# One kernel, two layers: a new order of the work outside the expert loops

**Profile.** One profiled execution on the slowest core, in us unless ns is written; L12 is line 12 of the kernel. 1 busy time (PEld: TensorE's weight loads), 2 busy tenths in 40 slices (PEclk: granted clock), 3 DMA queues, 4 the chain that ended last, 5 costly groups with the idle time before them and its releaser, 6 DMA issues. The chain is left out here.

```text
span 1861.6 us, 25672 instructions
## 1 busy us (share of the span) xinstructions
PE 1597.9 (86%) x7836; PEld 1176.8 (63%) x7836; DVE 1400.4 (75%) x1944; ACT 1190.0 (64%) x1552; POOL 533.8 (29%) x517
## 2 busy tenths in 40 slices
PE   6757999999999999948889885899999998989991
PEld 6745766666666666626778774576666665666660
DVE  5665888888888888846567566589888887888873
ACT  3325877888878788830254332588887877878770
POOL 1353323333332333111000035333333332323212
PEclk9688999999999999978889978899999999999996
DMA  6546999999999999952020234699999999999973
GB/s 230 181 156 189 366 362 368 365 365 363 353 347 367 350 351 370 314 164 68 24 102 1 96 139 158 197 367 370 368 368 367 369 358 355 355 356 362 354 250 103
DMA packets 154832, 514.02 MB, mean 276 GB/s; under 512 B 28960, under 2 KB 30560, under 8 KB 154720
## 3 DMA queue, kind: packets, MB, share of 16 engines
q1 hardware_dynamic: 121344, 437.32, 62.8%
q0 software_dynamic: 33408, 75.73, 16.7%
HBM read 485.60 MB, written 61.47 MB: 294 GB/s over the span
## 5 line engine op out<-in xcount | busy, mean ns | idle before, releaser
L908 DVE TENSOR_TENSOR split<-raw,split 128x1024 fp32r<-128x1024 f32 x780 | 919.3, 1220 | 79.9 <-ACT split L652 76.8
L1285 PE MATMUL psum<-split,xT 128*96 128x512 f32 (+1 forms) x3648 | 897.0, 402 | 20.9 <-DVE xT L919 9.8
L652 ACT ACTIVATE split<-raw 128x1024 fp32r<-128x1024 f32 x780 | 785.0, 1054 | 131.0 <-DMA raw<-in_expert_w 122.1
L1285 PEld LDWEIGHTS psum<-split,xT 128*96 128x96 f32 (+1 forms) x3648 | 607.9, 170 | 261.8 <-DVE split L908 16.6
L1285 PE MATMUL psum<-split,hT 128*96 128x512 f32 (+1 forms) x1632 | 401.5, 395 | 12.2 <-DVE xn L942 8.9
L617 POOL DMA_INDIRECT sums<-xn,work x128 | 185.8, 1452 | 788.8 <-ACT xn L754 615.4
L1285 PEld LDWEIGHTS psum<-split,hT 128*96 128x96 f32 (+1 forms) x1632 | 267.3, 164 | 123.0 <-issue 9.7
L919 DVE TENSOR_TENSOR xT<-psum,xT 128x384 fp32r<-128x384 f32 (+1 forms) x280 | 146.3, 564 | 103.7 <-ACT xT L657 103.5
L657 ACT ACTIVATE xT<-psum 128x768 fp32r<-128x768 f32 (+1 forms) x140 | 115.7, 826 | 154.1 <-PE psum L1291 153.5
L754 ACT ACTIVATE xn<-psum,work 96x1024 f32<-96x1024 f32 x128 | 142.0, 1109 | 102.3 <-PE psum L1285 101.8
L594 POOL COPY work<-work 96x1 int32 (+1 forms) x128 | 147.1, 1149 | 12.8 <-DMA work<-table 12.7
(11 more groups left out here) (140 smaller groups left out, 1006.1 us busy)
## 6 DMA issues: line engine op xcount, KB each, us to landing
raw<-in_expert_w SPq DMA_DIRECT2D x768, 512.0 KB, 11.9
raw<-in_shared_w SPq DMA_DIRECT2D x12, 512.0 KB, 8.3
raw<-in_attn_wqkv SPq DMA_DIRECT2D x8, 768.0 KB, 6.9
rows<-work POOLq DMA_DIRECT2D x8, 512.0 KB, 5.7
sums<-xn SPq DMA_DIRECT2D x8, 512.0 KB, 6.8
xn<-sums POOLq DMA_DIRECT2D x8, 512.0 KB, 5.4
raw<-in_attn_wo SPq DMA_DIRECT2D x8, 512.0 KB, 4.4
xn<-in_x SPq DMA_DIRECT2D x4, 512.0 KB, 10.2
```

The lines of the kernel that those rows point to most:

```text
L652: act.activation(split_slot(slot)[:, 0, cols], raw_slot(slot)[:, cols], ACT.Copy).then_inc(S[l]["head"], 1)
L908: dve.tensor_tensor(w[:, 1, cols], raw_slot(slot)[:, cols], w[:, 0, cols].bitcast(F32), ALU.subtract).then_inc(S[l]["tail"], 1)
L1285: mm = pe.matmul(out_ap, stationary(a), moving(b), start=first and k == 0, stop=last and k == len(PASSES) - 1)
```

**Old kernel.**

| | before |
|---|---|
| median of 3 runs | 1865.26 us |
| profiled execution, its own time | 1863.28 us |
| its span | 1861.6 us |
| PE, DVE, ACT, POOL busy | 86%, 75%, 64%, 29% |
| 180 to 760 us (experts, layer 0) | DMA share 1.03 and 1.04, PE busy 545 us of 580 |
| 1150 to 1800 us (experts, layer 1) | DMA share 1.00, PE busy 591 us of 650 |
| 0 to 180 us (pooling, dense stage 0) | PE busy 124 us, DMA share 0.48 to 0.57 |
| 800 to 1150 us (end of layer 0, attention, dense stage 1) | PE busy 280 us, DMA share 0.00 to 0.52 |
| 1800 to 1862 us (end) | PE busy 20 us, DMA share 0.33 |

**Reference program.**

```python
for i in range(DEPTH):                       # DEPTH = 2, SEQ = 512, D_MODEL = 1024
    mix = pool_mixer(x) if i == 0 else swa_attention(x)
    x = layer_norm(ALPHA * x + mix, ln_gain[i, 0], ln_bias[i, 0])
    ff = moe(x)
    x = layer_norm(ALPHA * x + ff, ln_gain[i, 1], ln_bias[i, 1])

def moe(x):                                  # 64 experts, 8 of them for each token
    scores = sigmoid(x @ w_router)
    sel = scores + b_router                  # 8 groups of 8 experts, the best 4 groups stay
    exp_idx = top_k(where(group_mask, sel, -inf), 8)
    gate = 2.5 * scores[exp_idx] / sum(scores[exp_idx])
    routed = sum over the chosen e: gate_e * ((silu(x @ w1[e]) * (x @ w3[e])) @ w2[e])
    return routed + (silu(x @ ws1) * (x @ ws3)) @ ws2
```

**Patch.**

- The lists are loaded by SyncE's queue, in the middle of its weight loads, and the stores of the shared expert's tiles to `sums` stand around them.
- In layer 1 the first tile's router product, `choose` and the two order matrices are moved into the last steps of attention. In both layers `rank` and `put` of every tile come earlier in the order of TensorE and VectorE. In layer 0 the splits of the first two shared weights come later.
- The hidden tiles of the dense stage take turns in two buffers (`hT` and a part of `xT`).
- The residual and the bias of attention's projection are added ahead of the projection's end.
- GpSimd issues the read-back of `sums` inside the round, without a wait for TensorE's end; the last four QKV loads no longer wait for it, and six rather than four QKV weights are split on VectorE ahead of the first LayerNorm.
- The line `at_end()` runs only where an expert has more than 96 tokens.

```diff
+    hT_odd = xT[:, 1, 0, 0:2 * FC, :].rearrange("p (s j) t -> p s j t", s=2)
+    def hT_of(b):
+        return hT_odd if isinstance(b, int) and b % 2 else hT
     def raw_slot(slot):
...
-    def run_rounds(eng, l, one_round):
+    def run_rounds(eng, l, one_round, at_end=None):
...
                 eng.nop()
+            if at_end is not None:
+                at_end()
         eng.nop()
...
+        def load_lists(l, rnd):
+            if isinstance(rnd, int):
+                sp.wait_ge(S[l]["table"], 16 * TILES * TOP_K)
+            else:
+                for b in range(2):
+                    sp.wait_ge(s_scat[l][b], 16 * (EXPERTS // 2) * rnd)
+                sp.sem_inc(s_sp_waited, 1)
+            src = table[l].rearrange("(r b a) x -> r b a x", a=16, b=SPREAD)
+            for k in range(SPREAD):
+                sp.dma_start(lists[k:CAP:SPREAD].rearrange("p e k -> p (e k)"),
+                             src[bass.ds(rnd, 1), k].rearrange("r a x -> (r a) x")).then_inc(S[l]["lists"], 16)
         def store_sums(l, t):
...
                                 store_sums(l, 0)
+                                load_lists(l, 0)
+                                store_sums(l, 1)
                             elif n == 2 and u == 2:
-                                for t in range(1, TILES):
-                                    store_sums(l, t)
+                                store_sums(l, 2)
+                                store_sums(l, 3)
+                else:
+                    load_lists(l, rnd)
                 with sp.Fori(int(isinstance(rnd, int)), EXPERTS // 8) as q:
...
                 sp.wait_ge(once["split_over"], 1)
-                for t in range(TILES):
-                    sp.wait_ge(s_acc_in[0][t], 16)
             sp.dma_start(wqkv_raw[:, k, :], i["attn_wqkv"][0, k * P:(k + 1) * P, :]).then_inc(s_wqkv[k], 16)
...
+            if l == 0:
+                order_matrices(l)
             for t in range(TILES):
                 if l and t == TILES - 1:
+                    order_matrices(l)
                     store_rows(l, 0)
+                    store_rows(l, 1)
                 rstd(2 * l * TILES + t)
-            for t in range(l, TILES):
+            for t in range(2 * l, TILES):
                 store_rows(l, t)
...
                         entry[:, t, k, :], None).then_inc(S[l]["table"], 16)
-            pool.wait_ge(S[l]["table"], 16 * TILES * TOP_K)
-        def load_lists(l, rnd):
-            src = table[l].rearrange("(r b a) x -> r b a x", a=16, b=SPREAD)
-            for k in range(SPREAD):
-                pool.dma_start(lists[k:CAP:SPREAD].rearrange("p e k -> p (e k)"),
-                               src[bass.ds(rnd, 1), k].rearrange("r a x -> (r a) x")).then_inc(S[l]["lists"], 16)
-            pool.wait_ge(S[l]["lists"], 16 * SPREAD * (rnd + 1))
-            hold_waits()
...
             def one_round(rnd):
-                load_lists(l, rnd)
+                if not isinstance(rnd, int):
+                    for t in range(TILES):
+                        pool.wait_ge(s_acc_in[l][t], 16 * rnd)
+                pool.wait_ge(s["lists"], 16 * SPREAD * (rnd + 1))
+                hold_waits()
                 run_steps(pool, rnd, body)
                 for b in range(2):
                     pool.wait_ge(s_scat[l][b], 16 * (EXPERTS // 2) * (rnd + 1))
                 hold_waits()
-            run_rounds(pool, l, one_round)
-            pool.wait_ge(once["pe_idle"], l + 1)
-            for t in range(TILES):
-                pool.dma_start(xn[:, t, :], sums[l][t * P:(t + 1) * P, :]).then_inc(s_acc_in[l][t], 16)
+                for t in range(TILES):
+                    pool.dma_start(xn[:, t, :], sums[l][t * P:(t + 1) * P, :]).then_inc(s_acc_in[l][t], 16)
+                if not isinstance(rnd, int):
+                    for t in range(TILES):
+                        pool.wait_ge(s_acc_in[l][t], 16 * (rnd + 1))
+                    hold_waits()
+            run_rounds(pool, l, one_round, lambda: pool.sem_inc(s["over"], 1))
         for l in range(LAYERS):
             norms_and_rows(l)
-            order_matrices(l)
             fill_table(l)
...
                 elif l == 0:
-                    act.wait_ge(s_mix, TILES)
+                    act.wait_ge(s_mix, TILES - 1 + t)
                 act.activation(xp[t % 2].rearrange("p (c a) -> p c a", c=CHUNKS),
...
                 act.wait_ge(s_wo, TILES - 1)
-            ordered_rows(0)
-            ordered_rows(1)
-            head(0)
-            if l:
+            if l == 0:
+                ordered_rows(0)
+                for u in (1, 2):
+                    for piece in range(PIECES):
+                        matrix_head(0, u, 1, piece)
+                ordered_rows(1)
+                head(0)
+            else:
+                ordered_rows(0)
+                head(0)
                 router_head(1)
+                ordered_rows(1)
+                probabilities(0)
                 act.wait_ge(s_wo, TILES)
             head(1)
             ordered_rows(2)
+            if l == 0:
+                probabilities(0)
             head(2)
-            probabilities(0)
             ordered_rows(3)
...
             probabilities(3)
-            hidden_head(l, Step(0, 0), P)
+            tile_hidden_head(l, 0)
             dense_silu(1)
             first_expert(1)
             for t in range(1, TILES):
-                hidden_head(l, Step(0, t), P)
+                tile_hidden_head(l, t)
                 if t + 1 < TILES:
...
                     n = b.after(1)
+                    if n.at(1):
+                        act.wait_ge(s["m2"], TILES)
                     rows_head(s["xhead"], n, CAP, [(s["xTready"], n.times(1, 1)), (s["m1"], n.times(1, -1))])
...
                     matrix_head(0, 0, 1, piece)
-        for u in (1, 2):
-            for piece in range(PIECES):
-                matrix_head(0, u, 1, piece)
         dense(0)
...
             act.activation(wqkv[:, 0, k, :], wqkv_raw[:, k, :], ACT.Copy).then_inc(s_qhead, 1)
-            if n == CHUNKS // 2 - 1:
-                rows_head(s_axhead, 0, P, [(s_axT, 1)])
+        rows_head(s_axhead, 0, P, [(s_axT, 1)])
         for t in range(1, TILES):
...
                 dve.wait_ge(s_par, 16 * 2)
-            layer_norm(t)
+            norm_stats(t)
+            if t == TILES - 1:
+                rows_tail(S[0]["xhead"], 1, S[0]["xtail"], 0, P)
+            norm_apply(t)
...
                 router_tail(0)
-            if t == 2:
-                shared_tails(0, 0)
-        shared_tails(0, 1)
-        rows_tail(S[0]["xhead"], 1, S[0]["xtail"], 0, P)
         dve.wait_ge(s_const, 32)
...
-            tile_tail(1)
-            choose(l, 0)
+            def tile_hidden_tail(t):
+                hidden_tail(l, Step(0, t), P, hT_of(t))
+            if l == 0:
+                tile_tail(1)
+                choose(l, 0)
+            else:
+                put(l, 0)
             tile_tail(2)
+            if l == 0:
+                put(l, 0)
             choose(l, 1)
-            put(l, 0)
             tile_tail(3)
+            put(l, 1)
+            if l == 0:
+                shared_tails(0, 0)
+                shared_tails(0, 1)
             shared_tails(l, 2)
             choose(l, 2)
             tile_hidden(0)
-            put(l, 1)
-            hidden_tail(l, Step(0, 0), P)
+            put(l, 2)
+            tile_hidden_tail(0)
             choose(l, 3)
             tile_hidden(1)
             first_expert(l, 0)
-            put(l, 2)
-            hidden_tail(l, Step(0, 1), P)
+            tile_hidden_tail(1)
             shared_tile(l, 0)
+            put(l, 3)
+            most_chosen(l)
             tile_hidden(2)
-            put(l, 3)
             first_expert(l, 1)
-            hidden_tail(l, Step(0, 2), P)
+            tile_hidden_tail(2)
+            tile_hidden(3)
             shared_tile(l, 1)
-            tile_hidden(3)
-            hidden_tail(l, Step(0, 3), P)
+            tile_hidden_tail(3)
             shared_tile(l, 2)
             first_expert(l, 2)
             shared_tile(l, 3)
-            most_chosen(l)
...
             if t == 0:
-                for n in range(CHUNKS // 2):
+                for n in range(6):
                     wqkv_tail(n)
...
                 rows_tail(s_axhead, 1, s_axtail, 0, P)
-                for n in range(CHUNKS // 2, CHUNKS):
+                for n in range(6, CHUNKS):
                     wqkv_tail(n)
...
             x = xn[:, n, :].rearrange("p (b n) -> p b n", b=2)
+            dve.wait_ge(s_biased, n + 1)
             for h in HALVES:
-                last = dve.scalar_tensor_tensor(out=x[:, h], in0=x[:, h], scalar=ALPHA, in1=ps_y[:, h],
-                                                op0=ALU.mult, op1=ALU.add)
+                last = dve.tensor_tensor(x[:, h], x[:, h], ps_y[:, h], ALU.add)
             last.then_inc(s_wo_used, 1)
...
                 divide(i - 2)
+            if projected(i - 1) is not None:
```

(93 more changed lines are left out.)

**Predicted.** The prediction took expert loops as DMA-bound and fixed, with gains only in the stages between, where engines wait for a chain: 13 + 10 + 4 + 2 = 29 us, 1865 - 29 = 1836 us, between 1821 and 1852.

**After the run.** New time over old: 0.984, so faster.

The changed kernel takes 1835.04 us (median of 4 runs, 1832.99 to 1836.62) against 1866.26 us for the kernel before in the same runs. The ratio is 0.984, with a 95% interval of 0.9817 to 0.9864: 31 us or 1.6% faster. Its profiled execution took 1835.13 us, with a span of 1833.3 us against 1861.6 before. Busy times hardly moved; what went is idle time between the expert loops.

The account below looks back on a forecast made before the run.

Parts of the forecast that it names:

- The loops keep their length: Expert loops of both layers: DMA engines are full there, so each loop should keep its length; no gain counted.
- Dense stage of layer 1: Attention to layer 1's first expert: last store 9 us sooner, lists 4 and 2, less 2 for tile 0; 13 us.
- Dense stage of layer 0: Before layer 0's experts: same tail as layer 1, but stores of three tiles already run back to back; 10 us.
- List loads by SyncE: Layer 1, behind the last table store: lists asked for some 4 us sooner and landing 2 us faster.
- Tile 0 chosen during attention: Layer 1: with earlier put, last store about 9 us sooner; its router and choose take about 2 us from the last projection.
- From layer 0 to attention: Between the layers: second half of QKV loads issued some 15 us sooner, removing TensorE's wait for a split; 4 us.
- The read-back at the very end: Kernel's end: the read-back gives 2 us.
- The way to the other side: SyncE, waiting for the table, starves first experts; loops give back the lists' gain and 6 us more: 1871 us; slower 0.03.

**Why the prediction was right in its time, and where its terms were wrong.**

The forecast was 1836 us, between 1821 and 1852, and the kernel takes 1835.04 us. The main cause is the new order of the two dense stages. With that order alone, and the list loads, the routing of tile 0, the read-back and the QKV loads as they were, the kernel takes 1836.06 us against 1860.81 before, 25 us less where the whole change gave 31 beside a kernel before of 1866.26 us, and TensorE starts on the first experts 14.1 and 17.7 us sooner, of 14.4 and 18.4.

**The loops keep their length, so the stages between them set the time: right within some us.** From first expert to last scatter every kernel of this study took 656 to 666 us, however early it began. The 6.4 us that layer 0's loop lost in the changed kernel's profiled execution fit no part of the change: in the kernels with one or more parts taken back the same loop took 659 to 664 us. What made it longer stays open.

**Dense stage of layer 1, 13 us forecast, 18.4 measured.** The forecast had the last table store 9 us sooner, since the last tile could not be chosen much sooner, and took 2 us off for the routing of tile 0 in the last projection. Behind attention the last store moved by 13.5 us (91.7 to 78.3). The premise on the last tile failed: VectorE starts to choose its experts 6.3 us sooner (61.8 to 55.5 us behind attention), and its `put`, the VectorE step that finds the places in the lists, ends 7.9 us sooner (76.1 to 68.2). The other 5.5 us are GpSimd's queue of stores, 1.26 us each, which the forecast did not count. Before, `put` of the third and fourth tile ended 4.8 us apart, so 12 of their 16 stores were left behind the last `put`, and 15.6 us passed to the last store. Now the third tile's eight stores are out by then, 8 are left, and it is 10.1 us. With `put` of the third tile alone moved back, the last store came 8.0 us later in layer 0 and 6.9 us in layer 1, of which 4.1 and 4.3 us were the queue and the rest a later `put` of the last tile, and the kernel took 1848.1 us, 13 us more by the medians. Behind the last store another 5.0 us went (22.1 to 17.2 us to the first expert).

**Dense stage of layer 0, 10 us forecast, 14.4 measured.** The same mechanism: the last store at 114.1 instead of 124.7 us, 10.6 us sooner, of which 5.1 us are the last tile's `put` (its end at 109.0 and 104.0) and 5.5 us the queue behind it (15.7 to 10.1 us). The forecast took less for this layer, because the stores of three tiles already ran back to back. The trace before shows otherwise: GpSimd idled 3.48 us ahead of the third tile's stores at 104.56, as in layer 1, and only the stores of the third and fourth tile ran in one train.

**List loads by SyncE, 6 us forecast for layer 1 (4 for the request, 2 for the landing): the step that failed.** The change in the trace is near that size, but with the new order in place the move of the loads is not what gives it, and its cost in the first gather was put at nothing. In the trace the request comes 5.6 us sooner behind the last store (7.7 to 2.1 us), and the index 4.2 us sooner behind the request (9.6 to 5.4). But 4.0 us go in the first gather, which takes 7.7 us until TensorE uses it, against 3.7: SyncE has just issued the tiles' stores and the next weights. In the kernels in which GpSimd loads the lists, SyncE issued its last load 4 to 8 us ahead of the gather, and the gather takes 3.4 to 4.3 us. This cause is read from the traces; no run moved the stores of the tiles alone. The Trainium skill, DMA: Bandwidth & Descriptors, section "Issuing engines are not separate DMA queues", says that DMAs started by ScalarE, SyncE or GpSimd end up on the same 16 DMA engines and interleave there; the traces agree, with 7.6 to 8.4 us for the gather behind the stores in every kernel in which SyncE loads the lists. And the request was late before mostly because GpSimd first waits for `most_chosen`, VectorE's maximum over the experts' counts, which stood at the end of the dense stage (1152.46, request at 1155.17). The change also moves that up: with the list loads given back to GpSimd in the changed kernel, the request comes 4.5 us behind the last store, 3.2 us less than before. From the last store to the first expert that kernel needs 17.3 us in layer 0 and 18.3 in layer 1, the changed one 17.3 and 17.2, and it took 1832.42 us: giving the loads back cost nothing. Alone on the kernel before they gave 9 us (1855.87 against 1865.04). The two moves take mostly the same wait away, and either one is enough; no run here moved `most_chosen` by itself, so its share rests on the traces.

**Tile 0 chosen during attention: counted as a part of the 9 us, at a cost of 2; worth nothing.** With it back in the dense stage the kernel took 1830.29 us, and the first expert of layer 1 started 94.4 us behind attention, against 95.4. It advances a tile whose stores were never the last ones; the last tile's `put` and the stores behind it end the chain.

**From layer 0 to attention, 4 us forecast, 0.5 measured.** The stall for a QKV split went, and from the first LayerNorm to the second tile's transposes it is 2.3 us less (25.0 to 22.7). But the read-back comes 1.7 us later behind the last scatter (9.4 to 11.2). The forecast had the second half of the QKV loads go out some 15 us sooner; it went out at 794.3 instead of 823.7, 29 us sooner and into the last scatters. At the kernel's end, where no weights are loading, the same code needs 6.6 us from scatter to read-back; here, with all eight QKV loads of 768 KB issued from 777.8 on, it needs 11.2. That the loads slow the scatters is read from this difference, not shown by a run of its own. With the read-back, the loads and the splits as they were, 37.0 us passed from the last scatter to the second tile's transposes, against 37.5.

**The read-back at the very end, 2 us forecast, 3.2 measured.** Right in kind: the read-back goes out 6.6 instead of 9.5 us behind the last scatter, and with it put back 35.4 us passed to the end, against 33.0. The kernel's time, 1835.11 us, could not resolve that.

So the total was right by luck, by errors that cancelled. The two dense stages gave 32.8 us where 23 were forecast, nearly all of it by the new order and not by the list loads or the early routing; the stage behind layer 0 gave 3.5 us less than forecast, the end 1.2 us more, and the two loops were 8.6 us longer in the profiled execution.

**The way to the other side, first experts starved of weights, did not occur.** SyncE does wait for the table amid its weight loads, but TensorE waited for the first gather and not for a weight (13.43 us, released by the gather's DMA), and it was busy for 56.6 of the 60 us that follow, in both layers and in both kernels.

**What to carry to other kernels.**

Where one engine issues a train of small DMAs for several tiles, ask how many of them are still to go when the last tile's data is ready: here 8 instead of 12 behind the last `put`, with that `put` itself 5 to 8 us sooner, moved what follows, and an earlier first tile did not. When two parts of a change remove the same wait, the trace after shows each of them at work; only taking back one at a time shows that one is free. Count also what was issued just ahead of the transfer that ends the chain: here lists that came sooner came with a first gather that took 4 us more and stood behind the stores of the tiles.

**What was not expected of the hardware.**

- A gather of 96 rows by GpSimd took 3.4 to 4.3 us from issue to TensorE's first use where SyncE had issued its last load 4 to 8 us ahead of it, and 7.6 to 8.4 us where three tile stores of 512 KB and two or three weight loads had gone out within the 5 us ahead of it.
- GpSimd's indirect stores of 128 entries mostly leave every 1.26 us (0.96 us and 0.30 us of issue), so the 32 stores of a layer take some 40 us of the queue, of the 95 us from attention's last transposes to the first expert.
- The six list loads took 8.1 to 9.6 us from request to index when GpSimd issues them, and 5.2 to 5.4 us when SyncE does in the changed kernel.
